# A transformer layer on eight cores: weight blocks rounded to bf16 by their first load instead of in DRAM, keys transposed as bf16, and the cache's keys and log gates fetched earlier

**Trace summary.** The page is one execution under the profiler, slowest core; times in us unless marked ns, Lnnn a source line. Parts: engine busy times, 40 slices in busy tenths (PEclk is TensorE's granted clock), DMA queues, the critical chain, the costliest instruction groups (busy, mean ns, idle before and its releaser), DMA issues.

```text
span 4514.3 us, 74722 instructions; the slowest of 8 cores (4466.0 to 4514.3 us)
## 1 busy us (share of the span) xinstructions
PE 3973.9 (88%) x23205; PEld 1702.1 (38%) x23205; DVE 1547.5 (34%) x2574; ACT 1698.8 (38%) x2723; POOL 1862.6 (41%) x2674
## 2 busy tenths in 40 slices
PE   4724898999999999989689789999999999998988
PEld 1311343434343343433334344444443434343333
DVE  1311534343324242331422343534252424223232
ACT  0210324253535446365022232434354453735610
POOL 1400635353434536345143434545444452634524
PEclk8756799999999999999789799999999999999999
DMA  9999573535344351533644765544443526144143
GB/s 163 160 145 158 122 209 121 184 113 169 121 143 138 103 178 58 189 82 78 184 125 139 241 192 155 156 154 151 143 150 114 167 83 207 48 145 127 57 149 122
DMA packets 547890, 637.02 MB, mean 141 GB/s; under 512 B 33744, under 2 KB 486420, under 8 KB 547516
## 3 DMA queue, kind: packets, MB, share of 16 engines
q1 hardware_dynamic: 470544, 537.51, 39.1%
q0 software_dynamic: 45776, 54.55, 9.3%
q10 hardware_dynamic: 31200, 40.19, 2.6%
HBM read 608.66 MB, written 96.94 MB: 156 GB/s over the span
## 4 chain that ended last, share of the span: by engine, by line
PE 72%; DMA 11%; issue 5%; ACT 5%; POOL 3%; DVE 3%; another core or an unknown queue 2%; SPq 0%; POOLq 0%; DVEq 0%; ACTq 0%
PE ps L517 69%; DMA wring<-win_b 4%; DMA wring<-wout_b 2%; ACT xpr L797 1%; PE ps L599 1%; DMA wring<-w_ada 1%; ACT h0r L758 1%; DVE xpr L926 1%; POOL xpr L1171 1%; DMA wring<-w_in 1%; DMA wring<-wdn_b 1%; DMA wring<-w_adaf 1%; DMA xpr<-xp 1%; POOL xraw L1152 1%
## 5 line engine op out<-in xcount | busy, mean ns | idle before, releaser
L517 PE MATMUL ps<-hT,wring 128*128 128x512 bf16 (+1 forms) x6528 | 1503.3, 375 | 216.9 <-DMA wring<-win_b 147.6
L797 ACT ACTIVATE xpr<-ps 128x1024 bf16<-128x1024 f32 (+4 forms) x1284 | 1057.9, 873 | 815.5 <-PE ps L517 813.1
L517 PEld LDWEIGHTS ps<-hT,wring 128*128 128x128 bf16 x6528 | 567.6, 99 | 997.9 <-issue 478.1
L517 PE MATMUL ps<-wring,u 128*128 128x512 bf16 x4160 | 918.0, 382 | 13.6 <-DMA wring<-wdn_b 12.0
L1238 POOL TENSOR_TENSOR u<-tmpr 128x512 bf16<-128x512 bf16 (+1 forms) x544 | 551.0, 1017 | 428.1 <-DVE tmpr L934 424.9
L934 DVE TENSOR_SCALAR tmpr<-ps 128x512 bf16<-128x512 f32 (+1 forms) x544 | 354.7, 658 | 1086.8 <-PE ps L517 1081.6
L1160 POOL TENSOR_TENSOR Vs<-rawV,kfac 128x128 bf16<-128x128 bf16 x1284 | 518.4, 416 | 254.5 <-PE ps L517 247.7
L517 PEld LDWEIGHTS ps<-wring,u 128*128 128x128 bf16 x4160 | 405.3, 98 | 505.8 <-issue 43.7
L1152 POOL TENSOR_TENSOR xraw<-xraw,tmpr 128x512 f32<-128x512 f32 x130 | 162.8, 1281 | 842.9 <-DVE tmpr L886 842.3
L517 PE MATMUL ps<-xpr,Vs 128*64 128x512 bf16 (+4 forms) x2568 | 462.2, 361 | 28.5 <-POOL Vs L1160 11.8
L517 PE MATMUL ps<-xpr,kfacB 128*64 128x512 bf16 (+4 forms) x2568 | 444.6, 350 | 0.0
(11 more groups left out here) (122 smaller groups left out, 2706.5 us busy)
## 6 DMA issues: line engine op xcount, KB each, us to landing
wring<-wup_b SPq DMA_DIRECT2D x136, 1024.0 KB, 5.6
wring<-wdn_b SPq DMA_DIRECT2D x136, 1024.0 KB, 5.9
wring<-win_b SPq DMA_DIRECT2D x96, 1024.0 KB, 7.7
wring<-wout_b SPq DMA_DIRECT2D x34, 1024.0 KB, 12.8
xpr<-xp SPq DMA_DIRECT2D x64, 512.0 KB, 6.3
xpr<-xp SPq DMA_DIRECT2D x128, 256.0 KB, 6.6
yp<-xraw SPq DMA_DIRECT2D x64, 512.0 KB, 5.8
kp<-u ACTq DMA_DIRECT2D x64, 256.0 KB, 6.6
```

The lines of the kernel that those rows point to most:

```text
L517: return e.matmul(out, lhsT=lhsT, rhs=rhs, start=start, stop=stop, skip_group_check=True)
L797: e.activation(Pr[0:TWk, a % 4, :, c0:W], psum[0:TWk, b:b + 2, c0:W], AF.Exp, scale=ATT_SCALE).then_inc(s_P, 1)
```

**Old kernel.**

- median time: 4525.86 us (4524.7 to 4593.27)
- profiled execution: 4515.84 us, span 4514.3 us on the slowest core
- TensorE busy: 3973.9 us, 88%
- 0 to 200 us: PE busy 42.10 and 75.56 us of each 100, granted clock 0.88 and 0.79
- 200 to 300 us: PE busy 24.70 us, clock 0.55, DMA share 0.99
- 300 to 400 us: PE busy 26.52 us, clock 0.60, DMA share 1.01
- 400 to 500 us: PE busy 62.30 us, clock 0.73, DMA share 0.85
- 500 to 600 us: PE busy 98.23 us, clock 0.81, DMA share 0.50
- 2200 to 2240 us (the cache's keys): PE busy 26.48 us of 40, clock 0.67
- median landing of a 1 MB block: w_up 5.6 us, w_down 5.9 us, w_in 7.7 us, w_out 12.8 us

**Computes.**

```python
def mix_inputs(h, w_in, b_f):
    p = h @ w_in
    q, k, v, fl, bg, cg, u = jnp.split(p, cuts, axis=-1)
    logf = jax.nn.log_sigmoid(fl.astype(jnp.float32) + b_f.astype(jnp.float32))
    return to_heads(q), to_heads(k), to_heads(v), logf, bg, cg * u

def run_layer(x, c, ...):
    sh1, sc1, gt1, sh2, sc2, gt2 = jnp.split(jax.nn.silu(c) @ w_ada + b_ada, 6, axis=-1)
    h = modulate(rmsnorm(x, g1), sh1, sc1)
    q, k, v, logf, bg, u = mix_inputs(h, w_in, b_f)
    att = attend(q, k, v, logf)        # softmax(q k^T * scale + F_q - F_k, causal) v, F = cumsum(logf)
    cv, conv_state = short_conv(u, conv_prev, w_conv)
    merged = jnp.concatenate([rmsnorm(att, g_att), rmsnorm(bg * cv, g_conv)], axis=-1)
    x = x + gt1[:, None, :] * (merged @ w_out)
    h = modulate(rmsnorm(x, g2), sh2, sc2)
    x = x + gt2[:, None, :] * (jnp.square(jax.nn.relu(h @ w_up)) @ w_down)
    return x, k, v, logf, conv_state   # a last adaLN RMSNorm gives y
```

**Modification.** Each block of w_in, w_up and w_down is now loaded once by a rounding transfer of GpSimd's queue straight into its ring slot, and SyncE stores the slot to a scratch array `wscr`, in which a block lies as 128 rows of 8 KB. Later uses read that copy; a slot is given to the next block only when its store has ended. The transfers from DRAM to DRAM of the three matrices are gone. The first use of w_up and w_down is iteration 1. `wout_b` takes the same layout. K is rounded by GpSimd into `kbf` ahead of its transposes, which are in bf16. The cache's keys are rounded in DRAM in iteration 3, loaded in 4 transfers of 1 MB into two buffers, and transposed eight tiles of 128 x 128 to a PSUM bank; VectorE and ScalarE empty the banks in turn. The cache's log gates are loaded at the start, and their sums are made before the last parts of the down projection.

```diff
+    wscr = dscr("wscr", [22, 128, 4096], BF16)
+    ckb = dscr("ckb", [PAST, ATT], BF16)
 # Plan.block
+        cast = key[0] == "ada" or key[0] in "quckvb" and key[1] == 0 or key[0] in ("up", "dn") and key[1] == 0
+        kept = cast and key[0] != "ada"
 # before a block goes to a slot
+    def slot_free(e, n):
...
+            written(e, old)
+        if plan.kept[n - 3]:
+            e.wait_ge(d_st[n % 3], 16 * plan.stored[n - 3])
 # TensorE, the cache's keys
-                    for j in range(PT):
-                        key = ("ck", j)
-                        e.wait_ge(d_ck[j % 4], 16 * (j // 4 + 1))
-                        for p in range(4):
-                            ins = e.transpose(bank(key)[:, p * 128:(p + 1) * 128], kst[:, j % 4, p * 128:(p + 1) * 128],
-                                              identF[:, :])
+                    for m in range(PT // 2):
+                        key = ("ck", m)
+                        e.wait_ge(d_ck[m // 4 % 2], 16 * (m // 8 + 1))
+                        for t in range(8):
+                            ins = e.transpose(bank(key).bitcast(BF16)[:, t * 128:(t + 1) * 128],
+                                              ckst[:, m // 4 % 2, m % 4 * 2 + t // 4, t % 4 * 128:(t % 4 + 1) * 128], identB[:, :])
 # TensorE, K of a prompt tile
-                    e.wait_ge(s_k, ntl0[i] + tl + 1)
+                    e.wait_ge(s_kb, ntl0[i] + tl + 1)
-                        ins = e.transpose(bank(key)[:, p * 128:p * 128 + TW], kst[0:TW, tl, p * 128:(p + 1) * 128],
-                                          identF[0:TW, 0:TW])
+                        ins = e.transpose(bank(key).bitcast(BF16)[:, p * 128:p * 128 + TW], kbf[0:TW, tl, p * 128:(p + 1) * 128],
+                                          identB[0:TW, 0:TW])
 # GpSimd
-        def cast(dst, src, c0, n, sem_):
-            e.dma_start(out=dst[:, c0:c0 + n], in_=src[:, c0:c0 + n]).then_inc(sem_, 16)
+        def first_block(key):
+            n = plan.block_of[key]
+            slot_free(e, n)
+            e.dma_start(out=wring[:, n % 3, :, :], in_=weight_source(key).rearrange(
                 "(c p) n -> p c n", p=128)).then_inc(d_wa[n % 3], 16)
 # GpSimd in iteration 1, after the squares of up tile f
+                        if it == 1 and f % 4 == 3:
+                            first_block(("up", 0, f // 4 + 3) if f < 20 else ("dn", 0, 0, f // 4 - 5))
-            if it == 0:
-                for half in range(2):
-                    cast(wdn_b, w_down, half * 512, 512, d_cdn[half])
+                if it == 1:
+                    first_block(("dn", 0, 0, 3))
+                    for oc in range(3):
+                        first_block(("dn", 0, 1, oc))
                 x2_sums(B, 0)
+                if it == 1:
+                    first_block(("dn", 0, 1, 3))
-                for name in "quckvb":
-                    cast(win_b, w_in, in_col[name], 512, d_cin[name])
+                    e.wait_ge(s_k, ntl0[i] + tl + 1)
+                    e.tensor_copy(kbf[0:TW, tl, :], kst[0:TW, tl, :]).then_inc(s_kb, 1)
-                if it == -1:
-                    for half in range(2):
-                        cast(wup_b, w_up, half * 2048, 2048, d_cup[half])
+            if it == 0:
+                for b in range(3):
+                    first_block(("up", 0, b))
+            if it == ck_it:
+                e.dma_start(out=ckb[:, :], in_=ck[:, :]).then_inc(d_ckb, 16)
 # SyncE
+        def block(key):
             n = plan.block_of[key]
+            slot = wring[:, n % 3, :, :].rearrange("p c n -> p (c n)")
+            if plan.kept[n]:
+                e.wait_ge(d_wa[n % 3], 16 * plan.landed[n])
+                e.dma_start(out=copy_of(key), in_=slot).then_inc(d_st[n % 3], 16)
+                return
+            slot_free(e, n)
+            if key[0] != "o":
+                first = plan.block_of[(key[0], 0) + key[2:]]
+                e.wait_ge(d_st[first % 3], 16 * plan.stored[first])
+            e.dma_start(out=slot, in_=copy_of(key)).then_inc(d_w[n % 3], 16)
...
+                for q in range(PT // 8):
+                    if q >= 2:
+                        written(e, ("ck", 4 * q - 5))
+                    e.dma_start(out=ckst[:, q % 2, :, :],
+                                in_=ckb[q * 1024:(q + 1) * 1024, :].rearrange("(t p) n -> p t n", p=128)).then_inc(d_ck[q % 2], 16)
```

More of the change, by code:

```diff
@@ L96, in __init__ @@
         self.blocks, self.block_of = [], {}
+        self.cast, self.kept, self.landed, self.stored = [], [], [], []
         self.order = {}
@@ L156, in __init__ @@
                 i = it + 1
+                if C.sample:
+                    self.use(("cF",))
+                    self.use(("cG",))
                 for b in range(4):
@@ L159, in __init__ @@
                 if C.sample:
-                    self.use(("cF",))
-                    self.use(("cG",))
-                    for j in range(PT):
-                        self.use(("ck", j))
+                    for m in range(PT // 2):
+                        self.use(("ck", m))
                 self.use(("fl", i))
@@ L195, in block @@
     def block(self, key, last_use):
-        self.block_of[key] = len(self.blocks)
+        n = len(self.blocks)
+        cast = key[0] == "ada" or key[0] in "quckvb" and key[1] == 0 or key[0] in ("up", "dn") and key[1] == 0
+        kept = cast and key[0] != "ada"
+        self.block_of[key] = n
         self.blocks.append((key, last_use))
+        self.cast.append(cast)
+        self.kept.append(kept)
+        self.landed.append(sum(self.cast[m] == cast for m in range(n % 3, n + 1, 3)))
+        self.stored.append(sum(self.kept[m] for m in range(n % 3, n + 1, 3)))
 def build_program(cfg):
@@ L268, in build_program @@
     plan = Plan(groups, PT)
+    kept_keys = [key for (key, last), kept in zip(plan.blocks, plan.kept) if kept]
+    ck_it = max(0, next(G.idx for G in groups if G.sample) - 5)
     c0_ = 3 * ATT + NH
@@ L317, in build_program @@
     cu = view(u1, 24576, [128, 4, GW + 2], F32)
-    lfc = view(u1, 16384, [128, PT, NH], F32)
+    lfc = sbuf("lfc", [128, PT, NH], F32)
+    ckst = view(u1, 0, [128, 2, 8, ATT], BF16)
     xraw = sbuf("xraw", [128, 4 * D], F32)
@@ L342, in build_program @@
     h0 = view(h0r, 0, [128, 4, D], BF16)
+    kbf = view(h0r, 4096, [128, 4, ATT], BF16)
     sqa = view(h0r, 0, [128, 4, GW], BF16)
@@ L382, in build_program @@
     d_col, d_wfl, d_brow = sem("rows_in"), sem("wfl_in"), [sem("brow_in%d" % i) for i in range(2)]
-    d_cin = {name: sem("win_cast_" + name) for name in "quckvb"}
-    d_cup, d_cdn = [sem("wup_cast%d" % i) for i in range(2)], [sem("wdn_cast%d" % i) for i in range(2)]
+    d_st = [sem("wring_out%d" % i) for i in range(3)]
     d_wa = [sem("ada_in%d" % i) for i in range(3)]
@@ L398, in build_program @@
     s_dd, s_df, s_cf = sem("dfac_diff"), sem("dfac_made"), sem("cfac_made")
-    s_q, s_k, s_kT, s_v, s_Vr = sem("q_made"), sem("kst_made"), sem("kT_made"), sem("vst_made"), sem("Vr_made")
+    s_q, s_k, s_kb, s_kT, s_v, s_Vr = sem("q_made"), sem("kst_made"), sem("kbf_made"), sem("kT_made"), sem("vst_made"), sem("Vr_made")
     d_lf, d_k, d_v, d_cv = sem("lf_out"), sem("k_out"), sem("v_out"), sem("conv_out")
@@ L412, in build_program @@
         sem("z_made"), sem("conv_squares"))
-    d_ck, d_cvb, d_lfc, d_cconv = [sem("ck_in%d" % i) for i in range(4)], sem("cache_v_in"), sem("clf_in"), sem("cconv_in")
+    d_ckb, s_ckA = sem("ck_cast"), sem("ckT_made_act")
+    d_ck, d_cvb, d_lfc, d_cconv = [sem("ck_in%d" % i) for i in range(2)], sem("cache_v_in"), sem("clf_in"), sem("cconv_in")
     s_lcj, s_lc, s_ckT = sem("cache_F_step"), sem("cache_F"), sem("ckT_made")
@@ L469, in freed @@
             return s_lc, 1
-        return s_ckT, key[1] + 1
+        return (s_ckT, s_ckA)[key[1] % 2], key[1] // 2 + 1
     def bank(key):
@@ L489, in block_in, with weight_source, copy_of, cache_k_tiles @@
         n = plan.block_of[key]
-        if n < CAST_BLOCKS:
-            e.wait_ge(d_wa[n % 3], 16 * (n // 3 + 1))
-        else:
-            e.wait_ge(d_w[n % 3], 16 * ((n - CAST_BLOCKS) // 3 + 1))
-        return n % 3
+        e.wait_ge((d_wa if plan.cast[n] else d_w)[n % 3], 16 * plan.landed[n])
+        return n % 3
+    def slot_free(e, n):
+        old = plan.blocks[n - 3][1]
+        if old[0] == "dnr":
+            if old[3] < 3:
+                e.wait_ge(s_dnr, 6 * old[1] + 3 * old[2] + old[3] + 1)
+            else:
+                written(e, ("dn", old[1], old[2], groups[old[1]].ntl - 1))
+        else:
+            written(e, old)
+        if plan.kept[n - 3]:
+            e.wait_ge(d_st[n % 3], 16 * plan.stored[n - 3])
+    def weight_source(key):
+        if key[0] == "up":
+            return w_up[:, key[2] * 512:(key[2] + 1) * 512]
+        if key[0] == "dn":
+            return w_down[key[3] * 1024:(key[3] + 1) * 1024, key[2] * 512:(key[2] + 1) * 512]
+        return w_in[:, in_col[key[0]]:in_col[key[0]] + 512]
+    def copy_of(key):
+        if key[0] == "o":
```

(87 more changed lines are left out.)

6 lines of the change are left out of this document (1 added, 5 removed).

**Effect.** New time over old: 0.9662, so faster.

The changed kernel takes 0.9662 of the time before, 95% interval 0.9621 to 0.9704. Its two comparable times are 4369.53 and 4375.43 us, against 4524.7 and 4525.86 us before; executions in which a die showed a lower clock, three of the changed kernel's five, are left out on both sides. The profiled execution of after took 4369.53 us, with a span of 4368.0 us against 4514.3 us before, so 146.3 us of span went.

A forecast was written before the change was run, and what follows sets the result against it. TensorE was taken to bound most of the kernel, but weight blocks and rounding transfers its first 480 us. The terms, -95 + 30 - 30 - 14 - 10, about -120 us, gave 4406 us, range 4345 to 4465.

The forecast's parts named there:

- Iteration 0 ends near 380 us: Start to end of iteration 0: about 60 MB left at 157 GB/s, ending near 380 us instead of 476, about 95 us gained.
- Iteration 1, 30 us added: Iteration 1: 13 rounding blocks and 16 stores through three ring slots, some 13 us of queues per block, adding 30 us.
- The cache's part, 30 us gained: Cache's keys: four loads of some 5.5 us and bf16 transposes take under 30 us instead of 60, gaining 30 us.
- K's transposes in bf16, 14 us gained: K transposes: half of 0.44 us per tile saved in bf16, for 65 tiles, gaining 14 us.
- Rows of 8 KB, 10 us gained: Blocks that TensorE waits for: rows of 8 KB may give some 10 us.
- The other side: Iteration 1: stores and rounding loads share slots badly, 26 us per block instead of 12, costing 220 us (4600 us); slower: 0.04.

**Why the prediction was right, and where its steps missed.**

The direction, the range (4345 to 4465 us) and the size were right: 4406 us was forecast and 4369.5 to 4375.4 us measured, with a gain of about 150 us instead of 120. That the total came out so close is in part luck. Up to the end of iteration 0 some 50 us more were gained than forecast and by the longer rows some 13 us more; iteration 1 cost 9 us more than forecast on the slowest core and 25 us more in the mean of the eight; and the 14 us of K's transposes did not show.

**The main cause.** The kernel got faster because rounding transfers left the first 480 us. Before, w_in, w_up and w_down were rounded from DRAM to DRAM, 22 MB beside the loads, in the very stretch in which TensorE needed its next blocks, x and the copies of w_out: DMA share 1.01 and TensorE busy 98.7 of 290 us in iteration 0. After, the share is 0.52 and iteration 0 ends at 330.3 us instead of 475.8. With w_up and w_down alone put back in DRAM it ended at 422.0 us: 92 of the 145 us gained there go with these two matrices' transfers. As iteration 1 then took 220 us instead of 273, that kernel was only about 50 us slower than the changed one in all. The other 54 us go with the rest of the weight change, and what in it brings them stays open: w_in's second rounding fell away, and its blocks are now read in rows of 8 KB instead of 1 KB. With rows of 1 KB and no rounding in DRAM iteration 0 ended at 330.3 us as well, but that run has none of the traffic beside which the rows might matter. The wait for w_in's second rounding itself is not the whole of it: its six transfers, issued at 168 to 172 us, had all landed by 288 us, and the kernel before then still waited for w_in's blocks, for 60 us until 376 us, with w_up's and w_down's transfers in flight. With all of the weight change but none of the cache's and K's, the ratio to the kernel before was 0.9739, against 0.9662 with everything, so 2.6 of the 3.4 per cent come from the weight blocks.

Those transfers run on GpSimd's queue and the delayed loads on SyncE's. The Trainium skill, page "DMA: Bandwidth & Descriptors", section "Rules for kernel authors", says that spreading transfers over the issuing engines brings no bandwidth, because all of them run on the same 16 DMA engines. The trace agrees: with 4 MB transfers of GpSimd's queue in flight, landing after a median of 79.9 and 179.0 us, loads of x by SyncE stood in the chain for 22.8 and 13.7 us, and for 5.2 us in the changed kernel. No run here moved a transfer from one issuing engine to another.

**The steps, one by one.**

- *"Iteration 0 ends near 380 us", 95 us gained.* The mechanism was right and the size off: it ended at 330.3 us, 145 us earlier. The bytes were estimated well (about 60 MB; 57.38 MB had moved by 340 us). What failed was to divide them by the old rate, 157 GB/s, as if the queues would still be full to the end. They were not: the share was 0.52 from 215 to 331 us. There the engines' own chain set the pace, over half of it TensorE. TensorE's work in the iteration had been put at some 140 us; the whole iteration took 115. TensorE was busy for 80.4 us of it instead of 98.7, with a granted clock of 0.78 instead of 0.61.
- *Nothing was forecast for the time up to attention 0.* It starts 29 us later, at 215.7 instead of 186.4 us. A slot of the ring is now free only when its block has been stored, and the load of w_in that TensorE waited for was issued at 169 us, behind a store, instead of 163, and took 36.2 us instead of 15.7. SyncE issues the stores from 139 us on, and the first issue was held for 17.6 us directly behind the load of the cache's log gates, which the change had moved to the start. In the kernel with the weight change alone, which has no such load there, the start was 7 us earlier in the mean of the eight cores (206.3 instead of 213.6 us). With the first two stores issued by GpSimd as soon as their blocks had landed it was 206.5 us too, and the kernel took the same time.
- *Iteration 1, 30 us added.* Right in mechanism, too small in size. It took 39.4 us more on the slowest cores (233.9 to 273.3) and 55 us more in the mean of the eight (218.8 to 273.8), for the reason given: rounding loads and stores share three slots and full queues, DMA share 0.96. With w_up and w_down rounded in DRAM it took 220 us.
- *The cache's part, 30 us gained.* Right in mechanism and size: its iteration got 35.1 us shorter, and with that part and K's transposes put back it was 27.8 us longer again; the cache's transposes themselves ran in 18 us instead of 45.
- *K's transposes in bf16, 14 us gained.* Not seen. Four of them did fall from 0.44 to 0.22 us in the chain, but iterations 11 to 14 took 952.7 us with them, 951.7 us with K in float32 and the new weight blocks, and 951.55 us in the kernel before. In the mean of the eight cores the first two are 950.7 and 951.0 us. The saved 0.9 us of an iteration does not show in its length: TensorE's waits for weight blocks in that stretch are 4.1 us after and 0.3 us before. What decides that was not tried.
- *Rows of 8 KB, 10 us gained.* Too small. With rows of 1 KB the mean of the eight cores was 23 us longer (4375.4 instead of 4352.2 us). All of that arose from iteration 2 on; iterations 0 and 1 ended at the same places.

The waits of TensorE in iterations 11 to 14, first after, then before:

```profile
PE ps L562 <- DMA wring<-wscr: 4.1, 3, 1.7
```

```profile
PE ps L517 <- DMA wring<-win_b: 0.3, 1, 0.3
```

**The other side.** The way to a slower kernel was that slots shared by rounding loads and stores take 26 us for each of 16 blocks. The stretch of iteration 1 in which these 16 blocks are used, from the end of iteration 0 to the end of the down projection, took 214 us (330.3 to 544.6), 13 us for each; before it was 165 us (475.8 to 641.2), 10 us for each:

```profile
641.18 0.70 DVE tmpr L886
```

**What to carry to other kernels.**

Where a start is bound by the queues, count every transfer in flight there and ask of each one when its data is first used: a conversion made ahead of need, on whatever queue, delays the load that TensorE waits for now. When such traffic is taken away, do not divide the remaining bytes by the old rate; find what bounds the stretch next. Here TensorE's granted clock rose with it, from 0.61 to 0.78. A copy stored out of a ring slot saves a second conversion, but it makes the slot's next load wait for the store, so it is cheap where the queues are half idle and costs where they are full. A small load of many short rows is not free either: ahead of stores that are urgent it went with an issue held for 17.6 us. And a saving of some tenths of a microsecond on TensorE need not show at the end: here the waits for the blocks behind it grew by as much.

**What the runs showed of the hardware that was not expected.**

- One store's issue on SyncE took 17.593 us where the median is 0.320 us, and everything behind it on that queue waited. It came directly behind a load of 4096 rows of 32 bytes. In each of the three kernels that issue the two in this order it was 16 to 21 us on all eight cores; in the kernel without that load there the longest issue of a store was 0.951 us, at the same DMA share of 1.06:

```profile
L1377 SPq DMA_DIRECT2D wscr<-wring x22: 319/320/17593, 139.3 to 529.3; - x22
```

- In the kernel before, loads of w_in's blocks in rows of 1 KB were held longer, with the 4 MB rounding transfers in flight: two issues of 25 to 52 us on each core, the longest on the slowest core 46.777 us. With the same 4 MB transfers in flight and w_in's blocks in rows of 8 KB the longest issue of such a load was 4.0 us on any core; w_in's second rounding was missing there too, so which of the two matters stays open:

```profile
L1320 SPq DMA_DIRECT2D wring<-win_b x96: 359/377/46777, 240.3 to 4088.9; - x96
```

- The rate at about the same DMA share differed with the mix: 214 GB/s at 0.96 in iteration 1 of after, where 13 blocks are rounded, and 151 GB/s at 1.01 in iteration 0 of before, where much of 22 MB is. Bytes are counted at the size written, and a transfer that rounds float32 to bf16 reads twice that, so part of the difference is in the counting.
- Rows of 8 KB instead of 1 KB cut the packets of SyncE's queue from 476336 to 110768 for the same 539.61 MB, but its share of the engines' time only from 40.7% to 37.0%.
